# Four instead of three query and key blocks ahead of the first scores of the second attention

### Which function is being tuned?

```python
hn = rms_norm_2(h, norm_mix[i])
# moba_mixer: w_qkv is [1024, 3 * 1024]
qkv = hn @ w_qkv
q, k = apply_rope(q, cos, sin), apply_rope(k, cos, sin)
s = jnp.einsum("bqhd,bkhd->bhqk", q, k) * HEAD_DIM ** -0.5
s = jnp.where(key_pos <= query_pos, s, NEG_INF)
p = jax.nn.softmax(s, axis=-1)
o = jnp.einsum("bhqk,bkhd->bqhd", p, v)
h = h + o.reshape(B, S, H * HEAD_DIM) @ w_o
```

### What does the change do?

`QK_AHEAD` goes from 3 to 4: on TensorE, ScalarE and VectorE one more block stands ahead of step 0, and each other block moves up by one place, so block 15 falls into step 5. The banks of the blocks stay as they were (0, 1, 2, 3, then 7 and 3 in turn), and so do the counts that blocks 4 and above wait for; the lines that name them are rewritten for that. Besides, the one-column activations on ScalarE, of which nothing reads the output, each write a column of their own; their number and order stay.

```diff
-        QK_AHEAD = 3
+        QK_AHEAD = 4
...
         def qk_bank(n):
-            return bank[n if n < QK_AHEAD else (QK_AHEAD, 7)[n % 2 == 0]][:, 0:S]
+            return bank[n if n < QK_AHEAD else (QK_AHEAD - 1, 7)[n % 2 == 0]][:, 0:S]
...
                 c = BASE["qk1"] + n
                 chunk_here(c)
-                if n == QK_AHEAD + 1:
+                if n == QK_AHEAD:
                     pe.wait_ge(acc_read, 4 * ACC_V1 + 4)
-                if n > QK_AHEAD + 1:
+                if n > QK_AHEAD:
                     pe.wait_ge(qk_read, n - 1)
...
-            fn(stats[:, 7:8], eps_col, ACT.Exp)
+            fn(stats[:, 10:11], eps_col, ACT.Exp)
             for n in range(QK_AHEAD):
                 rope_halves(n)
...
```

More of the change, by code:

```diff
@@ L1413, in step @@
                         roots(2 * n + 1)
-                        fn(stats[:, 7:8], eps_col, func)
+                        fn(stats[:, 44 + n:45 + n], eps_col, func)
                     if j:
@@ L1456, in _ @@
             split_high(3)
-            fn(stats[:, 6:7], eps_col, ACT.Sqrt)
+            fn(stats[:, 7:8], eps_col, ACT.Sqrt)
             split_high(4)
@@ L1529, in _ @@
             rx(RT - 1)
-            fn(stats[:, 6:7], eps_col, ACT.Sigmoid)
+            fn(stats[:, 8:9], eps_col, ACT.Sigmoid)
             def branch_gates():
@@ L1640, in _ @@
             late_splits(BASE["ffn0"], LATE)
-            fn(stats[:, 6:7], eps_col, ACT.Sqrt)
+            fn(stats[:, 9:10], eps_col, ACT.Sqrt)
             feed_forward(0)
@@ L1684, in _ @@
             late_splits(BASE["ffn1"], LATE)
-            fn(stats[:, 6:7], eps_col, ACT.Sqrt)
+            fn(stats[:, 11:12], eps_col, ACT.Sqrt)
             feed_forward(1)
@@ L1704, in latents_high @@
                     fn(r_high[:, LATENTS[n], :], c_norm[:, LATENTS[n], :], ACT.Copy).then_inc(latent_high, 1)
-            fn(stats[:, 6:7], eps_col, ACT.Sqrt)
+            fn(stats[:, 12:13], eps_col, ACT.Sqrt)
             for i, e in enumerate(C2_ORDER):
@@ L1757, in _ @@
             late_splits(BASE["ffn2"], LATE)
-            fn(stats[:, 6:7], eps_col, ACT.Sqrt)
+            fn(stats[:, 13:14], eps_col, ACT.Sqrt)
             feed_forward(2)
@@ L1769, in weighted @@
                 ins.then_inc(out_scaled, 1)
-            fn(stats[:, 6:7], eps_col, ACT.Sqrt)
+            fn(stats[:, 14:15], eps_col, ACT.Sqrt)
             squared(0)
```

### What did one profiled run look like?

How to read it: one execution, slowest core, us unless ns; L and a number is a source line. 1 busy time by engine, 2 the same in 40 slices (tenths; PEclk the granted TensorE clock), 3 DMA queues, 4 the chain that set the end, 5 groups by cost and what they waited for, 6 DMA issues and landing times.

```text
span 1138.2 us, 25181 instructions
## 1 busy us (share of the span) xinstructions
PE 1113.8 (98%) x9391; PEld 1076.8 (95%) x9391; DVE 872.7 (77%) x1640; ACT 712.6 (63%) x1296; POOL 88.8 (8%) x141
## 2 busy tenths in 40 slices
PE   9998999999999999999989999999999999999997
PEld 8998999988999999999889999999998889999997
DVE  6888878686578998888778588777777858876774
ACT  7768764476646666655699476555565836655553
POOL 0000000065200000000023100000001420000000
PEclk9998999999999999999999999999999999999999
DMA  7665645531373776666545357666653425776661
GB/s 250 195 207 185 185 126 164 170 112 57 91 207 130 208 225 195 191 195 186 166 150 148 101 158 221 206 192 195 190 153 102 130 87 164 214 217 191 194 192 37
DMA packets 52780, 190.28 MB, mean 167 GB/s; under 512 B 5984, under 2 KB 6240, under 8 KB 52704
## 3 DMA queue, kind: packets, MB, share of 16 engines
q1 hardware_dynamic: 52272, 188.11, 54.5%
q10 hardware_dynamic: 432, 1.12, 0.3%
HBM read 188.16 MB, written 1.05 MB: 166 GB/s over the span
## 4 chain that ended last, share of the span: by engine, by line
PE 85%; DVE 5%; ACT 5%; DMA 2%; issue 2%; SPq 0%; DVEq 0%; ACTq 0%
PE bank L619 25%; PE bank L621 24%; PE bank L620 24%; PE bank L738 2%; DMA w_raw<-weight_stream 2%; DVE w_low L1804 2%; PE bank L750 2%; ACT w_high L1301 1%; PE bank L627 1%; PE bank L629 1%; PE bank L628 1%; PE bank L767 1%; ACT h_high L1344 1%; ACT arena L1661 1%; PE bank L765 1%
## 5 line engine op out<-in xcount | busy, mean ns | idle before, releaser
L1301 ACT ACTIVATE w_high<-w_raw 128x1024 fp32r<-128x1024 f32 x355 | 374.1, 1059 | 262.6 <-PE bank L621 169.5
L1804 DVE TENSOR_TENSOR w_low<-w_raw,w_high 128x1024 fp32r<-128x1024 f32 x355 | 433.0, 1223 | 132.0 <-ACT w_high L1301 130.2
L619 PE MATMUL bank<-h_high,w_high 128*128 128x256 f32 x1760 | 494.4, 281 | 1.0 <-DVE w_low L1804 0.4
L621 PE MATMUL bank<-h_high,w_low 128*128 128x256 f32 x1760 | 487.4, 277 | 0.0
L620 PE MATMUL bank<-h_low,w_high 128*128 128x256 f32 x1760 | 487.4, 277 | 0.0
L619 PEld LDWEIGHTS bank<-h_high,w_high 128*128 128x128 f32 x1760 | 331.2, 188 | 6.2 <-issue 2.1
L620 PEld LDWEIGHTS bank<-h_low,w_high 128*128 128x128 f32 x1760 | 330.9, 188 | 0.0
L621 PEld LDWEIGHTS bank<-h_high,w_low 128*128 128x128 f32 x1760 | 330.6, 188 | 0.0
L619 PE MATMUL bank<-r_high,w_high 128*128 128x256 f32 x942 | 268.0, 285 | 9.3 <-DVE arena L1866 2.9
L620 PE MATMUL bank<-r_low,w_high 128*128 128x256 f32 x942 | 262.5, 279 | 0.0
L621 PE MATMUL bank<-r_high,w_low 128*128 128x256 f32 x942 | 262.4, 279 | 0.0
(11 more groups left out here) (224 smaller groups left out, 1071.9 us busy)
## 6 DMA issues: line engine op xcount, KB each, us to landing
w_raw<-weight_stream SPq DMA_DIRECT2D x355, 512.0 KB, 4.0
x<-x_in SPq DMA_DIRECT2D x4, 256.0 KB, 5.6
small<-small_in ACTq DMA_DIRECT2D x1, 937.5 KB, 4.7
out<-arena SPq DMA_DIRECT2D x3, 256.0 KB, 2.3
out<-arena SPq DMA_DIRECT2D x1, 128.0 KB, 2.5
out<-arena ACTq DMA_DIRECT2D x1, 128.0 KB, 2.6
small<-small_in ACTq DMA_DIRECT2D x1, 30.5 KB, 4.1
```

Of the source, the lines that this page charges most:

```text
L619: mm(out_ap, wh, high, start=start, stop=False, skip_group_check=True)
L621: return mm(out_ap, wl, high, start=False, stop=stop, skip_group_check=True)
L1301: fn(w_high[:, c % RING, :], w_raw[:, c % RAW, :], ACT.Copy).then_inc(high_ready, 1)
L1804: v.tensor_tensor(w_low[:, c % RING, :], w_raw[:, c % RAW, :], f(w_high[:, c % RING, :]), ALU.subtract).then_inc(low_ready, 1)
```

### How fast was the old version?

| | |
|---|---|
| median of 3 runs | 1141.34 us (1139.76 to 1141.94) |
| profiled execution, its own time | 1140.0 us |
| its span | 1138.2 us |
| TensorE matmul busy | 1113.8 us, 98% |
| TensorE weight load busy | 1076.8 us, 95% |
| VectorE busy | 872.7 us, 77% |
| ScalarE busy | 712.6 us, 63% |
| GpSimd busy | 88.8 us, 8% |
| mean granted TensorE clock | 0.993 of full speed |

### What was expected?

The prediction took ScalarE to bound the stage up to the third pair of scores and saw no idle on it until the seventh pair of exponents; 2.1 - 0.2 = 1.9 us on 1141.34 gave 1143.2 us, range 1140.6 to 1145.2.

### Did it help?

About level: a run takes 0.28% more time than it did.

| | before | after |
|---|---|---|
| median of 21 runs each | 1140.21 us | 1143.11 us |
| lowest to highest | 1137.40 to 1142.29 | 1140.04 to 1146.55 |
| ratio, with 95% interval | | 1.0028 (1.0020 to 1.0037) |
| span of the profiled execution | 1138.2 us | 1140.3 us |
| first query block to last scores | 62.98 us | 65.09 us |

A forecast was written before the change was run, and what follows sets the result against it.

The forecast's parts named there:

- The main term: At the output projection's start: the seventh pair's exponents end at 629.3 us, so TensorE starts 2.1 us later than before.
- The small wait for block 15's rotation: On TensorE before the last scores: this 0.2 us wait goes, since block 15 is already done.
- Nothing won back behind it: Behind the last scores: TensorE is busy 13.65 of 13.70 us, so none of the delay is recovered.
- The removed waits are worth nothing: Before the first three score steps: TensorE's waits, 3.27 us together, bring no gain, as no engine gets less work.
- three new waits for banks: Early bank waits of VectorE's rotations: if they hold ScalarE up by 1.5 us or more, slower, to 1145 us.
- The class: Whole kernel's time against before: chances faster 0.09, within 0.2% 0.54, slower by more than 0.2% 0.37.

### Why was the prediction right?

**The cause.** The change makes the kernel slower (1140.21 to 1143.11 us) because block 15 now stands before the seventh pair of exponents, and the output projection's first product reuses the score bank of head 13, which that pair reads. TensorE stands still there for 3.00 us. With the projection's first pieces in another bank and all else as changed, the kernel took 1139.14 us, 0.9997 (0.9988 to 1.0006) of the kernel before, and the wait was gone.

What holds the exponents up last is ScalarE, whose list is full from the values to that pair and now has block 15 (1.54 + 1.06 us) before it. With block 15 put behind the pair on ScalarE alone, the wait fell from 3.00 to 1.87 us, and the stretch from the first query block to the last scores from 65.09 to 64.43 us; the kernel before has 62.98. The rest is TensorE's own list, which the prediction did not reckon with: block 15 stands there, too, before the seventh pair of scores. Counted from the first block, these scores start 1.96 us later than before the change (58.01 and 56.05 us), so the exponents would be late on a free ScalarE as well. This second part is read from the traces; no run moves block 15 on TensorE alone.

**The main term, 2.1 us later at the projection: held.** The prediction reckoned that the exponents end later by one block of ScalarE's work, 2.65 us, less the 0.5 us by which TensorE had come to the projection after them. Counted from the first block's first product, the exponents end 2.59 us later in the traces (60.00 and 62.59 us). TensorE had come 0.41 us after them before the change, and comes 0.15 us after them now, so 0.26 us goes off; the prediction put the projection's start at 627.2 us, and the trace has it at 627.08. From the first block's first product to the projection's first, the traces have 60.41 us before (566.67 to 627.08) and 62.74 us after (565.47 to 628.21): 2.33 us.

**The small wait for block 15's rotation, 0.2 us: held.** From the projection's first product to the last scores it was 2.57 us before and 2.35 after, 0.22 us less. Together 2.33 - 0.22 = 2.11 us, where 1.9 were predicted.

**Nothing won back behind it: held.** The rest of the stage took 13.62 us before and 13.59 after.

**The removed waits are worth nothing: held.** The prediction gave no gain for the waits that the change takes away, as no engine gets less work. TensorE waited 2.25 + 0.56 + 0.46 = 3.27 us before the first three score steps, and all of that went, partly into three new waits for banks (1.81 us), which the prediction had only as a risk. They did not hold ScalarE up, which stayed full, so they do not count: the kernel with the projection's first pieces in another bank has these waits too (1.20, 0.25 and 0.42 us) and takes no longer than the kernel before.

**The class: the likeliest outcome named, within 0.2%, was not the one that came.** The forecast of 1.9 us lay below 0.2%. The medians differ by 2.9 us (0.25%), and the ratio of the runs is 0.28% (0.20 to 0.37), so the second likeliest, slower, came true. That 1143.2 us came so close to 1143.11 is partly luck: the kernel before was 1140.21 us in the comparison and not the 1141.34 us that the sum started from, and 1.9 us on 1140.21 make 1142.1.

The traces account for 2.1 of the 2.9 us. Whether the other 0.8 us are chance or a cost elsewhere stays open, but the runs leave little room for a cost: the lower end of the interval, 0.20%, is 2.3 us, the changed kernel with the projection's first pieces in another bank is at most 0.06% above the kernel before by its interval, and the changed kernel with block 5 in another bank, whose stretch is nearly that of the changed kernel (64.97 us), took 1.0017 (1.0004 to 1.0030) of it, some 1.9 us. The two traces, one execution each, differ by 1.2 us one way ahead of the stage and by 1.2 us the other way behind it.

### What carries over to other kernels?

Before a producer's work is moved ahead to close a consumer's gap, look whether a third engine does something for each piece, and whether that engine is full: if it is, the piece does not come sooner, it only pushes back what stands behind it in that engine's list, and the price appears where that is next needed, here 50 us later. The piece also pushes back the consumer's own later steps: here block 15 went before the seventh scores on TensorE, too. Then look at which buffer the first work behind the stage reuses; taking one that had already been read removed the whole loss.

The largest part of ScalarE's full list here is narrow copies: the swap of halves takes four copies of 32x256, 1.54 us in all, and the 16 blocks keep ScalarE busy with them for 24.1 of the 62.4 us from the values' read to the seventh pair of exponents, while one copy of 128x256 takes 0.38 us in the same trace. The Trainium skill says, on the page "ScalarE: Activation LUTs", section "What ACT_TABLE_LOAD costs", that an activation runs at one element per cycle and lane. Read so, its cost goes by columns and not by partitions, and the trace agrees, at 0.38 us for each of the four and for the wide one.

### What did the runs show that was not expected?

A block costs TensorE more where it stands alone than in a row. In the changed kernel blocks 0 to 2, which follow one another, took 2.74, 2.72 and 2.72 us from their first product to the next instruction, while the blocks between scores, transposes and outputs that neither wait nor end at a wait took 2.83 to 2.94 us. Blocks 5, 7 and 13, each behind a wait, took 3.00, 2.99 and 3.00 us. So up to 0.09 us is lost beside a listed wait, as blocks 13 and 15 show, which stand in the same place of their steps: block 13 waits 0.34 us and takes 3.00 (611.71 to 614.71), block 15 does not wait and takes 2.91 (start, us, instruction):

```profile
614.71 0.32 PE L765 MATMUL bank<-arena 128*64 128x128 f32 x1
...
619.76 0.37 PE L619 MATMUL bank<-h_high,w_high 128*128 128x256 f32 x1
...
622.67 0.32 PE L765 MATMUL bank<-arena 128*64 128x128 f32 x1
```

It is not lost each time: in the kernel with the projection's first pieces in another bank blocks 7 and 13 waited 0.25 and 0.42 us and took 2.90 and 2.91 us.

TensorE's granted clock can fall behind the gap before the first scores. In the trace of the kernel before with only the projection's first pieces moved, which has three blocks ahead and a wait of 2.23 us there, the granted clock was 1.00 of full speed (2.4 GHz) until shortly before 578.0 us, 0.50 (1.2 GHz) from there to about 581.1 us, and 1.00 again. TensorE had been at work again since 576.67 us when it fell. The trace of the kernel before has nearly the same gap, 2.25 us, and no such fall, nor has that of the changed kernel behind its 3.00 us (1.00 from 628.2 to 632.0 us). Why it fell in the one execution stays open.
